# The order of the experts decided on the chip, and query and key norms asked for block by block inside the scan

## What was changed

Two things are changed. First, a few small DVE operations work out an order of the experts: expert 0 stays first, then experts of the other kind (small or large, as compared with expert 0) and of its own kind take turns, each kind in the order of its numbers. The table now holds the flags by place and the expert's number at each place; SyncE and DVE load that number into a register, which addresses the weights and the routing columns. The table is announced after this work, and SyncE waits for it before the loads of the second expert. Second, the mean of squares of queries and keys is asked for block by block (one POOL operation for each block) while the states are built, block 3 with them; in layer 0 the queries and keys of each block are turned behind that block's scan sums, in layer 1 those of block 0 behind its own sums and the others after the scan.

```diff
@@ -230,6 +230,9 @@
         msg, mav = GATE[:, 2560:3072], GATE[:, 3072:3584]
         mat_even, mat_last = GATE[:, 3584:4096], mem[:, MSLOTS * MSLOT:MSLOTS * MSLOT + 256]
         mat = [mat_even] * (MSTEPS - 1) + [mat_last]
+        kind, rank = [GATE[:, 2560 + 16 * i:2576 + 16 * i].rearrange("p (w e) -> p w e", w=2) for i in range(2)]
+        pairs, taken = [GATE[:, 2592 + 64 * i:2656 + 64 * i].rearrange("p (e f) -> p e f", e=NE) for i in range(2)]
+        place = GATE[:, 2720:2728]
         mgu = [mem[:, i * MSLOT:i * MSLOT + 8192].rearrange("p (k w f) -> p k w f", k=KD, w=2) for i in range(MSLOTS)]
         mdn = [mem[:, i * MSLOT + 8192:(i + 1) * MSLOT].rearrange("p (f d) -> p f d", f=4) for i in range(MSLOTS)]
 
@@ -380,35 +383,41 @@
 
         def sizes(eng, e):
 
-            return (eng.value_load(table[0:1, 2 * e:2 * e + 1], min_val=0, max_val=1),
-                    eng.value_load(table[0:1, 2 * e + 1:2 * e + 2], min_val=0, max_val=1))
+            return [eng.value_load(table[0:1, NE * w + e:NE * w + e + 1], min_val=0, max_val=1) for w in range(2)]
+
+        def expert_at(eng, p):
+
+            return eng.value_load(table[0:1, 2 * NE + p:2 * NE + p + 1], min_val=0, max_val=NE - 1)
 
         def any_turn(eng):
 
-            at = 2 * NE + 2 * TURNS
+            at = 3 * NE + 2 * TURNS
             return eng.value_load(table[0:1, at:at + 1], min_val=0, max_val=1)
 
         def second_turns(eng):
 
-            return [eng.value_load(table[0:1, 2 * NE + 2 * i:2 * NE + 2 * i + 1], min_val=0, max_val=1)
+            return [eng.value_load(table[0:1, 3 * NE + 2 * i:3 * NE + 2 * i + 1], min_val=0, max_val=1)
                     for i in range(TURNS)]
 
         def turn_expert(eng, i):
 
-            return eng.value_load(table[0:1, 2 * NE + 2 * i + 1:2 * NE + 2 * i + 2], min_val=0, max_val=NE - 1)
-
-        def experts(eng, job):
+            return eng.value_load(table[0:1, 3 * NE + 2 * i + 1:3 * NE + 2 * i + 2], min_val=0, max_val=NE - 1)
+
+        def experts(eng, job, at=None):
 
             now = sizes(eng, 0)
+            which = [0] * NE
             for e in range(NE):
                 then = sizes(eng, e + 1) if e + 1 < NE else None
+                if at is not None and e + 1 < NE:
+                    which[e + 1] = at(eng, e + 1)
                 if e == NE - 1:
                     eng.wait_ge(again_ready, 1)
                     again = any_turn(eng)
                 with eng.If(now[0]):
-                    job(e, 64)
+                    job(e, 64, *which[e:e + 2])
                 with eng.If(now[1]):
-                    job(e, ROWS)
+                    job(e, ROWS, *which[e:e + 2])
                 now = then
             return again
 
@@ -1239,7 +1248,10 @@
 
                     wd_before = None
                     for e in range(NE):
-                        wg, wu, wd = [rows_of(w, e) for w in ("moe_w_gate", "moe_w_up", "moe_w_down")]
+                        if e == 1:
+                            sp.wait_ge(table_ready, 1)
+                        at = expert_at(sp, e) if e else 0
+                        wg, wu, wd = [rows_of(w, at) for w in ("moe_w_gate", "moe_w_up", "moe_w_down")]
                         for s in range(MSTEPS):
                             rows_loads(e, s, 0, wg, wu)
                             rows_loads(e, s, 1, wg, wu)
@@ -1286,9 +1298,9 @@
                 c.tell(nc.gpsimd.memset(hyp[:, :, :, SEQ + 1:SEQ + 2], 0.0), pads_ready)
                 h40 = mhalf[:, 0:40].rearrange("p (b h) -> p b h", b=NB)
                 rsqrt(srst[:, 0:NB], ssum[:, 0:NB], mhalf[:, 0:NB])
-                rsqrt(qrst[:, 0:nb, :], qsum[:, 0:nb, :], h40[:, 0:nb, :])
-                if nb < NB:
-                    rsqrt(qrst[:, nb:NB, 8:10], qsum[:, nb:NB, 8:10], h40[:, nb:NB, 8:10])
+                for b in range(NB):
+                    h0 = 0 if b < nb else HEADS
+                    rsqrt(qrst[:, b, h0:10], qsum[:, b, h0:10], h40[:, b, h0:10])
                 rsqrt(srst[:, 0:nb], ssum[:, 0:nb], mhalf[:, 0:nb])
                 h16 = mhalf[:, 0:16].rearrange("p (b h) -> p b h", b=NB)
                 rsqrt(grst[:, 0:nb, :], gs[:, 0:nb, :], h16[:, 0:nb, :])
...
@@ -1684,6 +1696,7 @@
                 src, sq = tokp[:, b, h0 * HD:10 * HD], junk_d[:, h0 * HD:640]
                 link(tt(sq, src, src, ALU.mult))
                 link(v.tensor_reduce(qsum[:, b, h0:10], sq.rearrange("p (h d) -> p h d", d=HD), AX_X, ALU.add))
+                mean_sq(qsum[:, b, h0:10], HD)
 
             def all_states(layer):
                 dve.wait_ge(a_free, marks["xsb", layer])
@@ -1700,6 +1713,7 @@
                     for r, nxt in to:
                         last = v.tensor_copy(hin[:, r, nxt, :], o[:, 256 * r:256 * r + 256])
                     V.give(last)
+                key_sums(layer, NB - 1)
                 c.done()
 
                 for i, (r, b) in enumerate(((0, 3), (0, 0), (1, 2), (1, 1))):
@@ -1766,17 +1780,10 @@
                     link(v.scalar_tensor_tensor(out=y, in0=y, scalar=srst[:, b:b + 1], in1=par("ssd_norm"),
                                                 op0=ALU.mult, op1=ALU.mult))
 
-            def key_rsqrt(layer):
-                nb = len(blocks_out(layer))
-                mean_sq(qsum[:, 0:nb, :], HD)
-                if nb < NB:
-                    mean_sq(qsum[:, nb:NB, 8:10], HD)
-                    ask_rsqrt()
+            def turn_keys(layer, b):
+
+                h0 = heads_of(layer, b)
                 ask_rsqrt()
-
-            def turn_keys(layer, b):
-
-                h0 = heads_of(layer, b)
                 x = tokp[:, b, h0 * HD:640].rearrange("p (h d) -> p h d", d=HD)
                 link(tt(x, x, bc(qrst[:, b, h0:10], HD), ALU.mult))
                 if h0 == 0:
@@ -1812,14 +1819,17 @@
                     if b >= 2:
                         ada_sums(0, LATE_TILES[b - 2])
                     ssd_sums(layer, b)
+                    if layer == 0:
+                        turn_keys(layer, b)
+                    elif b == 0:
+                        turn_keys(layer, 0)
                 if layer == 0:
                     ada_sums(0, LATE_TILES[2])
                     ada_sums(0, LATE_TILES[3])
                     scales(0, 3)
-                key_sums(layer, NB - 1)
-                key_rsqrt(layer)
-                for b in range(NB):
-                    turn_keys(layer, b)
+                else:
+                    for b in range(1, NB):
+                        turn_keys(layer, b)
                 ssd_norm(layer)
 
             def attention(layer):
@@ -2046,7 +2056,7 @@
                     last = v.tensor_scalar(gm[:, b, :], con("iota"), pe_col[:, b:b + 1], None, ALU.is_equal)
                 last.then_inc(g_ready, 1)
 
-            def expert_job(j, e, has_last, has_next, rows, turn=0):
+            def expert_job(j, e, has_last, has_next, rows, turn=0, after=None):
                 for s in range(MSTEPS):
                     dve.wait_ge(sg_ready, j * MSTEPS + (FFN_HALVES + s + 1))
                     n = MWIDTH[s] // 2 if rows < P else MWIDTH[s]
@@ -2064,7 +2074,7 @@
                                       ).then_inc(ce_ready, 1)
                         dve.wait_ge(ce_ready, j + 1)
                     if s == 2 and has_next:
-                        build_gather(j + 1, e + 1, 0.0)
+                        build_gather(j + 1, after, 0.0)
                     if not has_next:
                         gate_results(s, turn)
                 if rows < P:
@@ -2222,10 +2232,25 @@
                     build_gather(0, 0, 0.0)
                     v.memset(yacc, 0.0).then_inc(s_free, 1)
 
-                    tab = table[:, 0:2 * NE].rearrange("p (e w) -> p e w", w=2)
-                    link(v.tensor_copy(tab[:, :, 0], few))
-                    c.tell(v.tensor_copy(tab[:, :, 1], wide), table_ready)
-                    c.done()
+                    number = con("iota")[:, 0:NE]
+                    link(tt(kind[:, 1, :], few, few[:, 0:1].broadcast_to([P, NE]), ALU.is_equal))
+                    link(v.tensor_scalar(kind[:, 0, :], kind[:, 1, :], -1.0, 1.0, ALU.mult, ALU.add))
+                    link(v.memset(rank[:, :, 0:2], 0.0))
+                    for e in range(2, NE):
+                        link(tt(rank[:, :, e:e + 1], rank[:, :, e - 1:e], kind[:, :, e - 1:e], ALU.add))
+                    link(v.tensor_scalar(rank, rank, 2.0, None, ALU.mult))
+                    link(v.tensor_scalar(rank[:, 1, :], rank[:, 1, :], 1.0, None, ALU.add))
+                    link(tt(rank, rank, kind, ALU.mult))
+                    link(tt(rank[:, 0, :], rank[:, 0, :], rank[:, 1, :], ALU.add))
+                    link(v.memset(rank[:, 0, 0:1], -1.0))
+                    link(tt(pairs, bc_in(rank[:, 0, :], NE), bc(rank[:, 0, :], NE), ALU.is_lt))
+                    link(v.tensor_reduce(place, pairs, AX_X, ALU.add))
+                    link(tt(pairs, bc_in(place, NE), bc(number, NE), ALU.is_equal))
```

(26 more changed lines are left out.)

## What the kernel has to compute

```python
def rms_norm(x, g):
    return (x * lax.rsqrt(jnp.mean(x * x, axis=-1, keepdims=True) + EPS)) * g
...
def hybrid_mixer(hx, hc, rope_cos, rope_sin, lp, ctx_out):
    q_x, k_x, v_x, z_x, xbc_x, dt_x, hy_x = split_proj(hx @ lp['w_in'])
    q_c, k_c, v_c, z_c, xbc_c, dt_c, hy_c = split_proj(hc @ lp['w_in'])
    q_l = apply_axial_rope(rms_norm(_heads(q_x, ATT_HEADS), lp['q_norm']), rope_cos, rope_sin) * scale
    k_l = apply_axial_rope(rms_norm(_heads(k_x, ATT_KV_HEADS), lp['k_norm']), rope_cos, rope_sin)
    k_cx = rms_norm(_heads(k_c, ATT_KV_HEADS), lp['k_norm'])
    ...
    att_l = latent_window_attention(...)      # window 128, plus all context keys
    ssd_l, ssd_c = ssd_bidirectional(...)     # chunks of 128 tokens, forward and reverse scan
    y_l = merge_groups(att_l, ssd_l, z_x, hyena_operator(hy_x, lp), lp)
...
# layer 1's channel mixer: 8 experts, the two best of each of 256 tokens, softmax over those two
#   y = sum over experts of weight * ((silu(h @ w_gate[e]) * (h @ w_up[e])) @ w_down[e])
#   w_gate, w_up: [8, 1024, 2816], w_down: [8, 2816, 1024], float32
def reference(...):
    for i in range(DEPTH):                    # DEPTH = 2
        hx = rms_norm(x, norm1[i]) * (1 + mod[:, 1]) + mod[:, 0]
        mix_x, mix_c = hybrid_mixer(hx, hc, rope_cos, rope_sin, lp, not last)
        x = x + mod[:, 2] * mix_x
        x = x + mod[:, 5] * channel_mixer(rms_norm(x, norm2[i]) * (1 + mod[:, 4]) + mod[:, 3], i, ...)
        # layer 0: one dense gated FFN, for latents and context; layer 1: the experts, latents alone
    return x
```

## The kernel as it stood

| | us |
|---|---|
| time, median of 3 runs (2044.41 to 2049.94) | 2047.35 |
| the profiled execution's own time | 2046.99 |
| its span | 2045.1 |
| TensorE (PE) busy in it | 1834.6 (90%) |
| DVE busy | 541.4 (26%) |
| ACT busy | 281.4 (14%) |
| POOL busy | 25.6 (1%) |
| chain that ended last, share of PE | 82% |
| HBM read over the span | 434.92 MB, 213 GB/s |
| mean granted TensorE clock | 0.927 |

### One profiled run, no edit

The page is one execution under the profiler, slowest core; times in us unless marked ns, Lnnn a source line. Parts: engine busy times, 40 slices in busy tenths (PEclk is TensorE's granted clock), DMA queues, the critical chain, the costliest instruction groups (busy, mean ns, idle before and its releaser), DMA issues.

```text
span 2045.1 us, 20265 instructions
## 1 busy us (share of the span) xinstructions
PE 1834.6 (90%) x8590; PEld 888.2 (43%) x8590; DVE 541.4 (26%) x1311; ACT 281.4 (14%) x655; POOL 25.6 (1%) x31
## 2 busy tenths in 40 slices
PE   5999699699999999998896878899987998969897
PEld 2454344444444554445455555343332443323433
DVE  3115556442232343001316454101100010010012
ACT  2121133212000000000221321001100011000100
POOL 0000100000000000000000000000000000000000
PEclk8999789698999999999898587999997999979999
DMA  9123331135645695533111015999999999999881
GB/s 349 62 72 114 123 118 48 36 102 207 225 165 190 198 331 186 172 106 101 54 49 55 1 41 209 391 358 373 392 390 393 375 366 390 389 393 388 295 310 43
DMA packets 227097, 437.61 MB, mean 214 GB/s; under 512 B 9640, under 2 KB 79656, under 8 KB 226856
## 3 DMA queue, kind: packets, MB, share of 16 engines
q1 hardware_dynamic: 226984, 435.99, 59.1%
HBM read 434.92 MB, written 1.05 MB: 213 GB/s over the span
## 4 chain that ended last, share of the span: by engine, by line
PE 82%; DVE 6%; SPq 4%; issue 3%; DMA 3%; ACT 1%; POOL 1%; POOLq 0%; DVEq 0%
PE bank L1027 15%; PE bank L928 14%; PE bank L497 10%; PE bank L1040 7%; PE bank L984 6%; PE bank L935 4%; SPq L1227 3%; PE bank L596 3%; PE bank L714 2%; PE bank L608 2%; PE bank L991 2%; PE bank L735 2%; DVE mem L1571 2%; DVE Y L1571 2%; DMA mem<-in_moe_w_down 2%
## 5 line engine op out<-in xcount | busy, mean ns | idle before, releaser
L928 PE MATMUL bank<-mem,X 128*64 128x512 f32 (+1 forms) x1536 | 331.2, 579 | 47.8 <-issue 44.0
L1027 PE MATMUL bank<-mem 128*128 128x512 f32 (+1 forms) x768 | 313.7, 562 | 1.5 <-ACT mem L1305 1.5
L1305 ACT ACTIVATE mem<-bank 128x256 f32<-128x256 f32 (+4 forms) x260 | 115.7, 454 | 781.5 <-PE bank L1027 320.0
L497 PE MATMUL bank<-mem 128*128 128x512 f32 (+1 forms) x512 | 208.8, 566 | 4.8 <-ACT mem L1305 4.8
L928 PEld LDWEIGHTS bank<-mem,X 128*64 128x64 f32 x1536 | 108.6, 141 | 235.5 <-issue 221.5
L1027 PEld LDWEIGHTS bank<-mem 128*128 128x128 f32 x768 | 144.4, 192 | 148.0 <-issue 143.0
L1571 DVE TENSOR_TENSOR GATE<-GATE,bank 128x256 f32<-128x256 f32 (+1 forms) x72 | 23.8, 359 | 552.2 <-ACT GATE L1305 552.2
L1040 PE MATMUL bank<-mem 128*128 128x512 f32 x352 | 158.9, 592 | 0.0
L984 PE MATMUL bank<-mem,GATE 128*64 128x512 f32 x640 | 144.6, 594 | 2.9 <-DMA mem<-in_moe_w_down 2.9
L497 PEld LDWEIGHTS bank<-mem 128*128 128x128 f32 x512 | 99.1, 196 | 105.7 <-issue 96.9
L1305 ACT ACTIVATE GATE<-bank 128x256 f32<-128x256 f32 (+2 forms) x120 | 41.2, 371 | 587.0 <-PE bank L928 422.6
(11 more groups left out here) (206 smaller groups left out, 1423.8 us busy)
## 6 DMA issues: line engine op xcount, KB each, us to landing
mem<-in_moe_w_gate SPq DMA_DIRECT2D x80, 1024.0 KB, 13.7
mem<-in_moe_w_up SPq DMA_DIRECT2D x80, 1024.0 KB, 14.2
mem<-in_moe_w_down SPq DMA_DIRECT2D x40, 2048.0 KB, 16.1
mem<-in_w_ada SPq DMA_DIRECT2D x24, 1024.0 KB, 5.1
mem<-in_w_ada SPq DMA_DIRECT2D x10, 2048.0 KB, 8.5
mem<-in_ffn_w_gate SPq DMA_DIRECT2D x20, 1024.0 KB, 5.3
mem<-in_ffn_w_up SPq DMA_DIRECT2D x20, 1024.0 KB, 7.9
mem<-in_ffn_w_down SPq DMA_DIRECT2D x20, 1024.0 KB, 9.8
```

Of the source, the lines that this page charges most:

```text
L497: last = mm(o, lhsT(k), rhs(k), start=(k == 0), stop=(k == KD - 1))
L928: last = mm(o[64 * h:64 * h + 64, 0:n], xe[:, k, 0:64], gu[:, k, :, n // 2 * h:n // 2 * h + n // 2], start=k == 0, stop=k == KD - 1)
L1027: last = mm(bank[4 + b][:, 0:2 * u], ht[:, k, (b0 + b) * P:(b0 + b) * P + P], gu[:, k, :, 0:u], k == 0, k == KD - 1)
L1305: return nc.scalar.activation(o, i, func, **kw)
```

## Forecast, written ahead of the run

The prediction took the expert stage to run between DMA at 391 GB/s and TensorE, which bounds large experts. Its terms, 39 - 1 + 13 = 51 us less, gave 1996 us, range 1978 to 2020.

## Measured

Run time went down by 1.8%.

The changed kernel takes 2010.53 us (median of 4 runs, 2008.54 to 2011.82), the kernel before 2046.35 us (2044.41 to 2049.94): ratio 0.9822, 95% interval 0.9805 to 0.9839. The forecast was 1996 us, range 1978 to 2020.

A forecast was written before the change was run, and what follows sets the result against it.

The forecast's parts named there:

- TensorE would be the bound, with pauses of 11 us: Expert stage: TensorE needs 684 us for eight experts, and three small-to-large changes of 10.7 us make 716.
- 39 us forecast: Expert stage: with large and small experts in turn it ends at 1992 in place of 2031 us.
- The step from 1999 down to 1990: Expert stage's end: 1999 us at most, 1990 with the 96 us the first expert took, part of it started early.
- the last expert being large: End of the expert stage: DMA has little left to do in the large last expert, 186 GB/s.
- The cost of the table: Ordering work on DVE: some 26 small linked operations, 5 us, mostly hidden in TensorE's own start, so 1 us lost.
- the prediction's way to 2066 us: Expert weight loads: register addresses slow some 210 loads, DMA falls by a tenth, +70 us; chance of slower 0.04.
- The mixer's term: Mixer: earlier POOL requests and key turns save 8 us in layer 0 and 5 in layer 1, 13 in all.
- the waits for POOL, 6.8 and 4.5 us: Mixer, layers 0 and 1: these waits, 6.8 and 4.5 us, go from the chain.
- three of the four turns in layer 0's scan: Layer 0's mixer: three turns land between a block's sums and the next mix, delaying TensorE's products; only the last hides.
- the large term: Expert stage: alternating large and small experts, ending with a small one, saves 39 us.

## Review

### Why the prediction was right in its direction and range, and where its terms were off

**The main cause of the gain is that no small expert (up to 64 tokens) follows another small one any more.** An expert's weights are 34.6 MB, 88 us at the 391 GB/s that DMA reaches; a small expert's products take 67 us and a large one's 102 us. The kernel before went large, small, small, large, small, small, large, large. The second of two small experts waited for its weights and took 84.6 and 84.0 us from first product to last, 34 us together over 67.2. With small and large in turn none takes more than 67.2 us. With this order and the mixer left as it was, the kernel took 2014.0 us, 32 us less than before. Put back once, with the order fixed as large, small, small, large, small, large, large, small, the second small expert took 84.0 us again and the kernel 2017.4 us, against 1999.4 us with small and large in turn. The Trainium skill, "DMA: Bandwidth & Descriptors", section Where 436 GB/s comes from, puts the ceiling of the 16 ports at 435 GB/s; the measured 391 stays under it, and even at 435 an expert would load in 80 us (an estimate by that page), longer than a small one computes.

**That TensorE would be the bound, with pauses of 11 us, was right, but that 39 us forecast met 38.0 measured is in part luck.** The prediction set four large and four small experts at 99 and 72 us and three changes from small to large at 10.7 us, 716 us from a start at 1283 us, which gives an end at 1999. The three pauses are 11.01, 11.01 and 11.32 us. A large expert took about 102 us, though, and a small one 67.2 with 0.5 us ahead of it: the four large ones came to 13 us more than the sum has, the four small ones to 20 us less. The step from 1999 down to 1990 doesn't follow: with the first expert at 96 in place of 99 us the same sum gives 1996, and this expert took 101.4 us. The forecast stage, 1283 to 1992, is 709 us long, the measured one 710.4; the end at 1990.6 us comes from a start at 1280.2, so its nearness to 1990 shows nothing. DMA is close behind: a large and a small expert together take 181 us with their pause, while their weights take 177 us at 391 GB/s.

**The pauses are jumps over code; the prediction used their size and named no cause.** With the body for 96 rows put ahead of that for 64 rows, the pauses in front of large experts vanished and four of 10.9 to 13.2 us appeared in front of small ones. From one expert to the next TensorE stood still some 0.5 us where the next body is the next code, 4.4 to 6.5 us where one body is jumped over, and 10.5 to 13.2 us where two are. By the Trainium skill, "Runtime: NRT & Kernel Launch", section Instruction fetch mechanics, prefetch of instructions is sequential and a taken branch to code outside the fetched window stalls; the trace agrees with that, by the pauses just named, though it doesn't show the fetch itself.

**The end was not what made the difference.** The prediction also argued from the last expert being large, in which DMA has little left to do. The fixed order with one pair of small experts ends with a small one and is still 18 us slower than in turn. Starting small and ending large in turn took 2023.7 us, 24 more, of which some 11 are waits in the small expert in first place (78.3 us for 67.2; 6.1 for its last weights and 4.7 for DVE) and 8 are one more double jump net of a shorter start; about 5 stay open, and the end may have a share in them.

**The cost of the table was mis-sized: 1 us forecast, 4.4 us at the start and 2.5 at the end measured.** The forecast let most of the ordering work, 5 us by its count and 5.4 in the trace, hide behind TensorE's gather and its own start. But the table had been ready only 0.9 us before TensorE came to load its first flag (1272.8 and 1273.7 us before), and from that load to the first expert product it took 9.3 to 9.4 us in every run that starts with the jump over the small body. So 0.9 us was all that could hide: in the changed kernel the table came at 1270.8 us, the load at 1270.9, the first expert product at 1280.2. With the order fixed in the program the first expert product came 4.4 us sooner after the first gather product (12.5 us in place of 16.9), the store of the output was issued 2.5 us sooner after the last addition, and the kernel took 1999.4 us. These two are 6.9 of the 11 us to the changed kernel's 2010.5; the rest is of the size by which runs of the same code differ ahead of the experts. Why DVE announces its end later when the order comes from the table was not tried. That addresses from registers would slow the weight loads, the prediction's way to 2066 us, fell: the expert stage took 709.6 us with constants and 710.4 with registers.

**The mixer's term was mis-sized: 13 us forecast (8 in layer 0, 5 in layer 1), 3.5 to 6 measured.** The trace of the changed kernel comes to the experts 7.6 us sooner, but 1.4 of them lie ahead of the first product and differ as much between runs of the same code. In layer 0 the way from the same projection products to attention's first is 3.6 us shorter (90.1 to 86.6). In layer 1 the way from the first scan product that waits for DVE to attention's first is 1 to 3 us shorter (41.3 and 42.7 us in two runs with the old mixer, 39.9 and 40.3 in two with the new). Without the mixer part the kernel took 2014.0 us, 3.5 more than with it by the medians and 5.5 by the spans. That the waits for POOL, 6.8 and 4.5 us, would go, and that three of the four turns in layer 0's scan would delay the products, was right: TensorE's waits there grew by 4.4, 4.4 and 1.7 us. What was missing is the clock behind them. Behind each longer wait products ran at a lower granted clock: in the stretch 180 to 200 us it was 0.75, a mean of stretches at the two levels of 1.2 and 2.4 GHz, where it had been 1.00, and three groups of 16 products took 9.9, 9.1 and 8.4 us where each had taken 7.1, 6 us in all. The Trainium skill, "TensorE: Matmul & The Clock Gate", section What's actually happening, says that the array runs at half rate after idling and at full rate once it has been busy; the slower products behind the waits agree. With the turning moved back behind the scan and only the asking by blocks kept, the kernel took 2000.8 us, 10 less than with the change as it stands: asking early is the gain of this part (8.8 us in layer 0 by the same count), and turning early a loss of 5.2 us in layer 0 and 0.9 in layer 1. The other 4 us of the 10 are not accounted for and are of the size by which runs of the same code differ.

**The sum.** Forecast 39 - 1 + 13 = 51 us less; measured 35.8 by the medians and 38.4 by the spans (38.0 - 4.4 - 2.5 + 7.6 = 38.7 from the terms, of which 1.4 in the mixer's are no effect of the change). The direction and the mechanism of the large term were right, and the time of 2010.5 us lies in the range, but two of three terms were off by several us, both towards too fast.

### What to carry to other kernels

Where each job streams its own weights through a small buffer, compare load time and compute time job by job and not in the mean: put jobs with more compute than load between those with less. Here a job of 67 us of compute and 88 us of load took 84 us behind another such job and 67 behind one of 102 us. A short job in first place took 78 us, so a long one is the better start. Before work is moved into a gap of an engine, look at which engine waits for the instruction behind it; here TensorE's next products waited for the instruction behind DVE's gap, and each 4.4 us moved in cost 4.4 us and then a lower clock. Asking POOL early for its result and using it late was what paid.

### What the runs showed of the hardware

A body that isn't taken costs TensorE 4.4 to 6.5 us to jump over, two in a row 10.5 to 13.2 us, while falling into the next code costs 0.5 us; in the changed kernel that is 33 us at three changes of expert, now the largest idle time of its expert stage. Not all of it could be had: from one large expert's first product to the next one's are 181 us, and the weights of two experts take 177 us at 391 GB/s, so an estimate from these numbers is 4 us for each of the three pairs, about 12 of the 33 us, before DMA becomes the bound. This was not tried. Between the last write of a table in memory and the first product that depends on it lie 9.5 us, about 6 of which are again a jump: with the body that is wanted standing first, the distance from the first gather product to the first expert product fell from 16.9 to 10.6 us.
